# Denominators of a head closed at job 20 of the next, operand copies every fourth job, one maximum per score job

## The chip, the cores and the metric

One core of one Trainium2 chip. The metric is the device time of the program in microseconds (us). Before the change the median of three runs is 1336.96 us (1336.7 to 1340.86).

## The reference

One decoder layer with three branches, of which the change touches one: the attention of the 2048 prompt tokens. Eight heads; a head's key has 64 columns of its own and 32 rotated ones shared by all heads.

```python
def attend_prompt(q_abs, q_rope, ckv, krope, pos):
    ...
        s = mla_scores(qa_b, qr_b, ckv, krope)
        s = jnp.where(pos[None, :] <= qp_b[:, None], s, -jnp.inf)
        p = jax.nn.softmax(s, axis=-1).astype(ckv.dtype)
        return jnp.einsum('bhqk,bkr->bqhr', p, ckv)
```

All matrices are float32, and so are the results. Around the attention stand the projections, the pooling and the convolution branch ahead of it, the attention of 32 sample tokens and the gated output projection behind it.

## The kernel before

Four stages follow one another: projections (to about 400 us), the prompt's attention (`stage2`, 409 to 872 us), the samples' attention, the output. Only `stage2` is concerned.

**Jobs.** A head's 2048 queries are four groups of 512. Head 0 takes the groups in the order 0, 1, 2, 3, the others in the order 3, 2, 1, 0. A job (`units`) is one tile of 128 keys against one group: scores, transposed (keys on the partitions), exponentials, their sum, their product with the values. Group G has 4 (G + 1) jobs, a head 40, all heads 320. In heads 1 to 7, jobs 0 to 15 belong to group 3, 16 to 27 to group 2, 28 to 35 to group 1, 36 to 39 to group 0. The last four jobs of a group are diagonal: their tiles are 512, 384, 256 and 128 queries wide and get a mask.

**Precision.** The scores are made of three TensorE (PE) matmuls of split operands: leading part times leading part, and each leading part times the other's rest. The leading parts of head h + 2's operands are written by four copies on ScalarE (ACT) (`hi`, two of the queries, two of the keys, 1024 columns each), the rests by two subtractions on GpSimd (POOL) (`split`), after POOL has added the two halves of the rotation (`rotated`). The tables `ADD_AT`, `HI_AT` and `LO_AT` say ahead of which job each of them stands. `load_raw` on SyncE (SP) brings the next head's raw operands once `split` has read the last ones. Head 1's and head 2's operands are both made during head 0.

**Maxima.** Before a group's scores are computed, each query needs its row maximum. PE computes one matmul of leading parts per 128 queries and 512 keys (`maximum`, 40 a head), into one of three PSUM banks `mb`; VectorE (DVE) adds the mask on a diagonal one and reduces it; when a group is done, DVE reduces the partial maxima (`tops`), PE transposes them (`row`), ACT copies the row and sends it by DMA into the operand, where it is subtracted by the score matmul itself. Maxima run 30 jobs ahead of the scores.

**The order.** One list, `steps`, holds maxima, rows, scores, value batches and denominators in the order in which PE issues them. Each engine walks the same list and does its part, so the list sets the order on all of them. Per job n, `done` says how many maxima are paid for: in heads 1 to 7 a job counts 3 if it isn't diagonal and 1 if it is, scaled to 40 a head. A value batch (up to 8 jobs' products with the values) is issued three jobs after its last score job. The three banks `mb` go round over maxima, rows and denominators alike: whichever comes k-th waits until the (k - 3)-th has been read.

**Sums.** The exponentials of a group are added up on DVE (`run`; every diagonal job, and every third of the rest) and on POOL (the others). ACT starts a running sum by a copy (`begin`, two jobs after the group's first job for DVE) and takes it out (`take`, two jobs after the group's last). `denominators(h)` closes head h: four sums are reduced over the partitions by matmuls with ones, ACT copies the bank and sends it to DRAM. It stands at job 10 of head h + 1.

**Lines.** L1543 to L1549 `paid` and `done`; L1562 the place of the denominators; L1596 to L1602 the three tables; L1782 `bank`; L1803 the maximum's matmul, L1816 the row's transpose, L1839 to L1843 the scores, L1859 the values, L1871 the denominators (PE); L1913 the operand copies, L1925 the exponentials, L1933 `begin`, L1940 `take`, L1949 and L1951 the row's copy and DMA, L1959 and L1961 the denominators' copy and DMA, L1968 and L1973 the halves of the output (ACT); L2038 the mask, L2040 the reduction, L2059 the running sum (DVE); L1707 `rotated`, L1715 and L1717 `split` (POOL). Score job n needs the score bank of job n - 3, that is, its exponentials done; there are three (`BANKS`), and 20 buffers of exponentials (`RING`).

Of the kernel before, what the change touches and what calls it, by code (L numbers as in the profile page):

```python
# [1435 lines left out]
def stage2(nc, a, keep):  # L1436
# [7 lines left out]
    with ctx:  # L1444
# [34 lines left out]
        HU, U = len(units) // HEADS, len(units)  # L1479
# [9 lines left out]
        diagonals = {}  # L1489
# [16 lines left out]
        for g, (h, G) in enumerate(groups):  # L1506
            held = []
            for kt in range(TILES * (G + 1)):
                n = start_of[g] + kt
# [32 lines left out]

        paid = [0]  # L1543
        for n in range(HU, 2 * HU):
            paid.append(paid[-1] + (1 if n in diagonals else 3))
        steps, waiting, m = [], [], 0
        for n in range(U):
            done = n if n < HU else n // HU * HU + paid[n % HU] * HU // paid[HU]
            goal = min(U, done + min(LEAD, FIRST_LEAD + (n if n < 8 else 4 + n // 2)))  # L1549
            while m < goal:  # L1550
                steps.append(("max", m))
                m += 1
                if m == max_end[maxima[m - 1][0]]:
                    waiting.append((m + (5 if n > 8 else 0), n + (3 if n > 8 else 0), maxima[m - 1][0]))
                while waiting and (m >= waiting[0][0] or n >= waiting[0][1]):
                    steps.append(("row", waiting.pop(0)[2]))
            while waiting and n >= waiting[0][1]:
                steps.append(("row", waiting.pop(0)[2]))
            steps.append(("score", n))
            if n - LATE in batch_after:  # L1560
                steps.append(("value", batch_after[n - LATE]))
            if n % HU == 10 and n > HU:  # L1562
                steps.append(("den", n // HU - 1))
        steps += [("value", b) for n, b in batch_after.items() if n + LATE >= U]
        steps.append(("den", HEADS - 1))
# [29 lines left out]
        RAW_AT = {(0, 1): 2, **{(h, 3): h + 3 for h in range(HEADS - 3)}}  # L1595
        HI_AT, ADD_AT, LO_AT = {}, {}, {}  # L1596
        for h in range(1, HEADS):
            n = 8 if h == 1 else (h - 2) * HU + 26
            ADD_AT[n] = h
            for q in range(4):  # L1600
                HI_AT[n + 3 + 2 * q] = (h, q)
            LO_AT[n + 6], LO_AT[n + 11] = (h, 0), (h, 1)  # L1602

        with nc.Block() as block:
            @block.sync
# [1301 lines left out]
def build(nc, a):  # L2907

    with nc.sbuf_tensor("ident", [P, P], F32) as ident, nc.sbuf_tensor("rstd_all", [P, GROUPS * TILES + 1], F32) as rstd_all, \
            nc.sbuf_tensor("big", [P, 2 * KC, GROUP], F32R) as big:  # L2910
        keep = {"ident": ident, "rstd_all": rstd_all, "big": big,
                "landed": [nc.alloc_semaphore(f"landed{i}") for i in range(GROUPS)],
                "cleared": nc.alloc_semaphore("cleared")}
        stage1(nc, a, keep)

        nc.clear_and_free_semaphores(keep["stage1_sems"])
        nc.all_engine_barrier()
        with nc.sbuf_tensor("rden", [P, HEADS, GROUPS * TILES + 1], F32) as rden:
            keep |= {"rden": rden, "den_rows": nc.dram_tensor("DEN", (HEADS * GROUPS, GROUP), F32, kind="Internal").ap()}
            with nc.sbuf_tensor("shared", [P, 4 * D_MODEL], F32) as shared, nc.sbuf_tensor("q2a", [P, 2, SEQ], F32R) as q2a, \  # L2920
                    nc.sbuf_tensor("k2a", [P, 2, SEQ], F32R) as k2a, nc.sbuf_tensor("v2a", [P, SEQ // P, 2 * VDIM], F32R) as v2a:
                keep |= {"rows": shared[:, :], "den_t": shared[:, 4 * D_MODEL - P:]}
                keep |= {"q2a": q2a, "k2a": k2a, "v2a": v2a}
                sample_operands(shared, keep)
                stage2(nc, a, keep)
                with nc.sbuf_tensor("w_gate", [P, 2, KC, D_MIX], F32R) as w_gate, nc.sbuf_tensor("xraw0", [P, KC, P], F32) as xraw0:
                    keep |= {"w_gate": w_gate, "xraw0": xraw0}
                    stage3(nc, a, keep)
                    stage4(nc, a, keep)
# [102 lines left out]
```

## Time and profile before

| | |
|---|---|
| median of three runs | 1336.96 us |
| the profiled execution's own time | 1335.89 us |
| its span, first to last instruction | 1334.1 us |
| mean granted TensorE clock | 0.974 |
| PE busy over the span | 1243.7 us (93%) |
| DVE, ACT, POOL busy | 683.2, 521.8, 660.2 us |
| the prompt's attention | 409 to 872 us |

The rows further down come from three views. Windows: a stretch, its length in us, then the busy us (and count of instructions) of PE, PEld (TensorE's weight loads), DVE, ACT and POOL, the granted clock, the DMA engines' share, GB/s. Waits: who waited for whom, us in total, times, the longest. Timelines: start, duration, engine, line, operation, tiles and shapes, with equal neighbours merged (x2 is two of them) and the engine's idle time before an instruction in square brackets. The granted clock is given as a share: 1.00 is 2.4 GHz, 0.50 is 1.2 GHz.

### The profile page before, as it was taken

How to read it: one execution, taken by the hardware profiler on the slowest of the kernel's cores; microseconds unless marked ns; L12 is line 12 of the kernel's file. 1: busy time of each engine (PE TensorE's matmuls, PEld its weight loads, DVE VectorE, ACT ScalarE, POOL GpSimd, SP SyncE). 2: the span in 40 equal slices, each digit the busy share in tenths (PEclk: the TensorE clock that was granted, in tenths of full speed). 3: DMA queues.
4: the chain of work that ended last, by engine and by line, in shares of the span. 5: the costliest groups of instructions: out<-in, count | busy, mean ns of one | idle time of the engine just before them, and what ended most of it. 6: DMA issues, size and time to landing. Idle time of an engine off the chain costs nothing. (4 is left out here: it accounts for less than half of the span.)

```text
span 1334.1 us, 18961 instructions
## 1 busy us (share of the span) xinstructions
PE 1243.7 (93%) x6384; PEld 918.3 (69%) x6384; DVE 683.2 (51%) x1225; ACT 521.8 (39%) x1021; POOL 660.2 (49%) x597
## 2 busy tenths in 40 slices
PE   6997999989968899999999999998899999999998
PEld 5775877868746556665565666565788888888875
DVE  3586976867837666666575675233231312122122
ACT  6523333343125546564664655533331212122121
POOL 6436236262538876686866855469321222222212
PEclk9997999999988899999999999999899999999999
DMA  8458134260155330414324121782453232323121
GB/s 279 136 33 248 33 105 172 76 202 16 54 190 118 81 92 22 111 31 103 83 51 107 29 56 41 199 237 75 152 187 95 84 106 67 124 63 127 48 83 41
DMA packets 143047, 138.62 MB, mean 104 GB/s; under 512 B 57797, under 2 KB 113318, under 8 KB 141414
## 3 DMA queue, kind: packets, MB, share of 16 engines
q1 hardware_dynamic: 135654, 113.83, 30.3%
q0 software_dynamic: 4624, 14.93, 3.9%
q10 hardware_dynamic: 2672, 8.65, 2.2%
q8 instruction: 51, 0.84, 0.3%
q14 instruction: 46, 0.38, 0.1%
HBM read 99.95 MB, written 46.78 MB: 110 GB/s over the span
## 5 line engine op out<-in xcount | busy, mean ns | idle before, releaser
L2040 DVE TENSOR_REDUCE mx<-mb 128x1 f32<-128x512 f32 (+2 forms) x320 | 189.1, 607 | 91.3 <-PE mb L1803 83.9
L1925 ACT ACTIVATE prob<-sc 128x512 f32<-128x512 f32 (+1 forms) x320 | 163.7, 530 | 144.3 <-PE sc L1841 87.2
L2698 PE MATMUL m<-w_gate,q2a 128*128 128x512 f32 x768 | 180.9, 395 | 0.2 <-POOLq L2674 0.2
L994 DVE SCALAR_TENSOR_TENSOR acc<-aT,cols,acc 128x512 f32<-128x512 f32 x232 | 163.0, 751 | 8.5 <-DVE yn L1074 0.7
L2698 PEld LDWEIGHTS m<-w_gate,q2a 128*128 128x128 f32 x768 | 144.8, 190 | 30.2 <-POOLq L2674 0.5
L2870 DVE SCALAR_TENSOR_TENSOR shared<-m,rq,g_post 128x512 f32<-128x512 f32 x32 | 22.6, 747 | 253.3 <-POOL rq L2668 253.3
L1209 PE MATMUL mm<-big,w_in 128*128 128x512 f32 x576 | 138.4, 397 | 0.8 <-ACTq L708 0.5
L1731 POOL TENSOR_TENSOR acc_p<-acc_p,prob 128x512 f32<-128x512 f32 x80 | 102.3, 1279 | 69.3 <-ACT prob L1925 65.3
L1209 PEld LDWEIGHTS mm<-big,w_in 128*128 128x128 f32 x576 | 107.3, 188 | 27.0 <-issue 2.6
L2664 POOL TENSOR_TENSOR rq<-sq 128x1 f32<-128x1 f32 x16 | 3.1, 194 | 209.5 <-ACT junk L2804 209.5
L2804 ACT ACTIVATE junk<-m 128x512 bf16<-128x512 f32 x32 | 19.1, 597 | 214.0 <-PE m L2698 214.0
L2698 PE MATMUL m<-big,k2a 128*128 128x512 f32 x384 | 95.1, 397 | 1.6 <-issue 1.6
L2059 DVE TENSOR_TENSOR run<-run,prob 128x512 f32<-128x512 f32 (+3 forms) x136 | 75.2, 553 | 32.8 <-ACT prob L1925 28.3
L1201 PE MATMUL mm<-w_in,big 128*128 128x416 f32 x384 | 79.0, 362 | 10.8 <-POOL big L491 9.8
L2698 PEld LDWEIGHTS m<-big,k2a 128*128 128x128 f32 x384 | 71.8, 188 | 19.6 <-issue 2.8
L1201 PEld LDWEIGHTS mm<-w_in,big 128*128 128x128 f32 x384 | 72.7, 192 | 15.3 <-issue 12.2
L1859 PE MATMUL pv<-prob,v2a 128*64 128x512 f32 (+3 forms) x400 | 81.8, 547 | 0.4
L2698 PE MATMUL m<-w_out_b,k2a 128*128 128x512 f32 x288 | 70.8, 390 | 0.0
L2656 POOL TENSOR_TENSOR q2a<-xraw,q2a 128x1024 fp32r<-128x1024 f32 x15 | 36.3, 2423 | 58.3 <-ACT q2a L2792 58.3
L1859 PEld LDWEIGHTS pv<-prob,v2a 128*64 128x64 f32 x400 | 31.1, 140 | 45.8 <-issue 38.0
L2698 PEld LDWEIGHTS m<-w_out_b,k2a 128*128 128x128 f32 x288 | 54.1, 188 | 11.8
L2038 DVE TENSOR_TENSOR mb<-mb,mask 128x128 f32<-128x128 f32 x112 | 32.7, 292 | 51.6 <-PE mb L1803 50.8
(362 smaller groups left out, 2475.8 us busy)
## 6 DMA issues: line engine op xcount, KB each, us to landing
xraw<-in_xT SPq DMA_DIRECT2D x17, 512.0 KB, 4.0
LAT<-in_cache_ckv SPq DMA_DIRECT2D x128, 64.0 KB, 2.2
k2a<-Y SPq DMA_DIRECT2D x16, 512.0 KB, 4.9
shared<-in_x SPq DMA_DIRECT2D x16, 512.0 KB, 4.2
out_y<-shared SPq DMA_DIRECT2D x16, 512.0 KB, 2.9
xtok<-in_x ACTq DMA_DIRECT2D x14, 512.0 KB, 4.9
shared<-QT SPq DMA_DIRECT2D x7, 768.0 KB, 6.3
xT<-in_xT POOLq DMA_DIRECT2D x16, 256.0 KB, 4.7
```

Source lines behind the costliest of these rows:

```text
L994: dve.scalar_tensor_tensor(out, src, dw[:, c, k:k + 1], part, ALU.mult, ALU.add).then_inc(s["conv"], 1)
L1201: last = pe.matmul(bank[0:A.rows, 0:TOK_COLS], src[:, pw_, k, j * P:j * P + A.rows], w_in[:, px, k, 0:TOK_COLS], start=(k == 0 and q == 0) ...
L1209: last = pe.matmul(bank[:, :], w_in[:, pw_, k, c0:c0 + P], hT[:, px, k, :], start=(k == 0 and q == 0), stop=(k == KC - 1 and q == 2))
L1731: pool.tensor_tensor(acc_p[:, g % 2, :], src, prob[:, n % RING, :], ALU.add).then_inc(s["add_p"], 1)
L1859: ins = pe.matmul(pv[r:r + VDIM, q0:GROUP], vals[v_slot(h)][:, kt, :], prob[:, (start_of[g] + kt) % RING, q0:GROUP], start=(kt < 2), stop= ...
L1925: act.activation(prob[:, n % RING, q0:GROUP], sc[n % BANKS][:, q0:GROUP], ACT.Exp).then_inc(s["exp"], 1)
L2038: dve.tensor_tensor(block, block, mask[:, :], ALU.add).then_inc(s["masked"], 1)
L2040: dve.reduce_max(mx[:, g % 2, t % TILES, c:c + 1], mb[k % MAX_BANKS][:, 0:w], AXX).then_inc(s["max_out"], 1)
L2059: dve.tensor_tensor(out, out, prob[:, n % RING, q0:GROUP], ALU.add).then_inc(s["add_d"], 1)
L2656: pool.tensor_tensor(hT[:, b, 1, :, :], xraw[b][:, :, :], f32(hT[:, b, 0, :, :]), ALU.subtract).then_inc(s["split"], 1)
L2698: last = pe.matmul(out, w(pw_, k), x(px, k), start=(k == 0 and q == 0), stop=(k == n - 1 and q == 2))
L2870: dve.scalar_tensor_tensor(ot[0:n, b, c * GROUP:(c + 1) * GROUP], mm[2 + c][0:n, :], rq[0:n, b, 1:2], g_post[0:n, c * GROUP:(c + 1) * GROU ...
```

## The change

Three edits, all of them of places in the order. First, every job counts 1 in `paid`, so that `done` grows by one a job: in heads 1 to 7 exactly one maximum stands ahead of each score job. Second, the denominators of the last head stand at job 20 instead of 10. Third, for the operands of heads 2 to 7 the rotation stands at job 24 instead of 26 of the head two before, the four copies at jobs 27, 31, 35 and 39 instead of 29, 31, 33 and 35, and the two subtractions at jobs 32 and 41 (job 1 of the next head) instead of 32 and 37. Those of head 1 stay where they were. With the maxima the rows move too: in heads 1 to 7 they come at jobs 1, 9, 13 and 29 instead of 39, 8, 11 and 25.

```diff
--- before.py
+++ after.py
@@ -1542,7 +1542,7 @@
 
         paid = [0]
         for n in range(HU, 2 * HU):
-            paid.append(paid[-1] + (1 if n in diagonals else 3))
+            paid.append(paid[-1] + (1 if n in diagonals else 1))
         steps, waiting, m = [], [], 0
         for n in range(U):
             done = n if n < HU else n // HU * HU + paid[n % HU] * HU // paid[HU]
@@ -1559,7 +1559,7 @@
             steps.append(("score", n))
             if n - LATE in batch_after:
                 steps.append(("value", batch_after[n - LATE]))
-            if n % HU == 10 and n > HU:
+            if n % HU == 20 and n > HU:
                 steps.append(("den", n // HU - 1))
         steps += [("value", b) for n, b in batch_after.items() if n + LATE >= U]
         steps.append(("den", HEADS - 1))
@@ -1595,11 +1595,11 @@
         RAW_AT = {(0, 1): 2, **{(h, 3): h + 3 for h in range(HEADS - 3)}}
         HI_AT, ADD_AT, LO_AT = {}, {}, {}
         for h in range(1, HEADS):
-            n = 8 if h == 1 else (h - 2) * HU + 26
+            n, apart = (8, 2) if h == 1 else ((h - 2) * HU + 24, 4)
             ADD_AT[n] = h
             for q in range(4):
-                HI_AT[n + 3 + 2 * q] = (h, q)
-            LO_AT[n + 6], LO_AT[n + 11] = (h, 0), (h, 1)
+                HI_AT[n + 3 + apart * q] = (h, q)
+            LO_AT[n + 4 + apart], LO_AT[n + 5 + 3 * apart] = (h, 0), (h, 1)
 
         with nc.Block() as block:
             @block.sync
```

## Rows read from the trace of the kernel before

**Rows 1.** Windows by head: head 3.

```profile
592.00:648.00 56.00, 53.51 (x270) 34.28 (x269) 35.85 (x78) 32.33 (x63) 39.68 (x28) 1.00 0.31 74
```

**Rows 2.** Waits of PE, heads 1 to 6 (475 to 817 us).

```profile
PE sc L1839 <- ACT prob L1925: 6.6, 6, 1.3
PE mb L1803 <- DVE mx L2040: 4.7, 12, 0.4
PE mb L1803 <- ACT den L1959: 2.1, 6, 0.3
```

**Rows 3.** Timeline of PE, head 3, jobs 8 and 9.

```profile
601.33 0.40 PE L1841 MATMUL sc<-q2a,k2a 96*128 96x512 f32 x1
602.14 0.47 PE L1803 MATMUL mb<-k2b,q2b 96*128 96x512 f32 x1 [0.41 <-DVE mx L2040]
602.98 0.50 PE L1803 MATMUL mb<-k2b,q2b 96*128 96x512 f32 x1 [0.37 <-DVE mx L2040]
```

**Rows 4.** Timelines of PE, then ACT, head 3, job 11.

```profile
608.62 1.07 PE L1871 MATMUL mb<-acc,ones 128*32 128x512 f32 x8
...
609.78 0.27 PE L1816 MATMUL mb<-ident,top 128*4 128x128 f32 x1
610.40 0.50 PE L1803 MATMUL mb<-k2b,q2b 96*128 96x512 f32 x1 [0.35 <-ACT den L1959]
...
609.75 0.60 ACT L1959 ACTIVATE den<-mb 128x512 f32<-128x512 f32 x1 [4.01 <-PE mb L1871]
610.38 0.52 ACTq L1961 DMA_DIRECT2D DEN<-den  x1
```

**Rows 5.** Timeline of PE, head 3, job 36.

```profile
639.93 0.47 PE L1803 MATMUL mb<-k2b,q2b 96*128 96x512 f32 x1
641.67 0.47 PE L1839 MATMUL sc<-q2a,k2a 97*128 97x512 f32 x1 [1.26 <-ACT prob L1925]
```

**Rows 6.** Timeline of ACT, head 3, jobs 31 to 34.

```profile
635.81 1.05 ACT L1913 ACTIVATE big<-shared 96x1024 fp32r<-96x1024 f32 x1
...
639.47 0.60 ACT L1973 ACTIVATE odd<-pv 64x512 f32<-64x512 f32 x1
639.96 1.04 ACT L1913 ACTIVATE big<-shared 64x1024 fp32r<-64x1024 f32 x1
641.03 0.76 ACT L1925 ACTIVATE prob<-sc 128x384 f32<-128x384 f32 x2
```

**Rows 7.** Timeline of DVE, head 3, around jobs 8 and 9.

```profile
600.52 0.69 DVE L2059 TENSOR_TENSOR run<-run,prob 128x512 f32<-128x512 f32 x1
601.11 0.29 DVE L2038 TENSOR_TENSOR mb<-mb,mask 128x128 f32<-128x128 f32 x1
601.44 0.56 DVE L2040 TENSOR_REDUCE mx<-mb 128x1 f32<-128x384 f32 x1
601.91 0.29 DVE L2038 TENSOR_TENSOR mb<-mb,mask 128x128 f32<-128x128 f32 x1
602.24 0.69 DVE L2040 TENSOR_REDUCE mx<-mb 128x1 f32<-128x512 f32 x1
```

**Rows 8.** Timelines of PE, ACT and POOL, head 0, jobs 30 to 32.

```profile
455.87 0.40 PE L1839 MATMUL sc<-q2a,k2a 97*128 97x512 f32 x1
...
456.80 0.40 PE L1839 MATMUL sc<-q2a,k2a 97*128 97x512 f32 x1
...
462.51 0.80 PE L1839 MATMUL sc<-q2a,k2a 97*128 97x512 f32 x1 [4.29 <-ACT prob L1925]
...
460.78 1.06 ACT L1913 ACTIVATE big<-shared 96x1024 fp32r<-96x1024 f32 x1 [4.57 <-POOL shared L1707]
...
456.22 4.52 POOL L1707 TENSOR_TENSOR shared<-shared 32x2048 f32<-32x2048 f32 x1 [5.96 <-DMA shared<-QT]
```

**Rows 9.** Windows right after job 36 of heads 2 and 5.

```profile
585.90:589.20 3.30, 3.30 (x11) 1.54 (x12) 1.14 (x3) 1.37 (x4) 3.30 (x5) 0.50 0.02 5
...
756.60:759.80 3.20, 3.20 (x11) 1.62 (x12) 1.17 (x3) 1.39 (x4) 3.20 (x5) 0.50 0.00 0
```

## The prediction

> **What bounds the kernel now.** The change touches the attention of the prompt alone, so I read that stretch: eight heads, from 409 to 872 us, 40 jobs each (a job is one 128-key tile's scores against up to 512 queries). First the windows by head: in head 3 PE is busy 53.51 of 56 us, DVE 35.85, ACT 32.33, POOL 39.68 [rows 1]. PE sets the pace and no other engine is full; what can be won is the time in which PE waits. Then the waits of PE in heads 1 to 6: for exps (6.6 us, 6 times), for maxima (4.7, 12 times), for the copied denominators (2.1, 6 times) [rows 2]. 12 and 6 over six heads say that these are the same places in every head, so I looked them up in the timeline of head 3. A wait of PE has to be read from start to start, since a matmul's drawn end runs past the start of the next: one maximum and three score matmuls of 512 columns take 0.93 us, 0.233 each (the two PE lines at 455.87 and 456.80 in [rows 8]).
>
> - Job 9 has two maxima. The score matmul before them starts at 601.33, so they were due at 601.56 and 0.23 later; they start at 602.14 and, instead of 602.37, at 602.98 [rows 3]: 0.58 + 0.61 = 1.19 us.
> - Job 11: after the denominators (1.07 us of PE) come a 128-wide maximum, a row transpose and a maximum that needs the denominators' bank. ACT's copy frees it at 610.35, PE starts at 610.40, 0.62 after the transpose; 0.35 of that is drawn as idle [rows 4]. Matmuls overlap, so I take nearly all of it, 0.6 us.
> - Job 36: its maximum starts at 639.93, its scores at 641.67 [rows 5]. 1.74 less 0.23 for the maximum is 1.5; 1.26 is drawn as idle; I take 1.4 us.
>
> **The change, part by part.** Written out job by job, the new order of heads 1 to 7 has exactly one maximum in front of every score job; before, wide jobs got up to two and the 16 diagonal ones about every second one. The instructions are the same, only their places differ.
>
> *Maxima.* Why does DVE hold PE at job 9? Jobs 3 to 9 hold ten maxima, six of them with a mask addition, and at 600.52 comes an addition to the running sum; the 384-wide reduce ends at 602.00, the 512-wide at 602.93 [rows 7], and with three banks PE starts its next maxima 0.14 and 0.05 after those ends [rows 3]. Afterwards jobs 3 to 9 hold seven maxima. DVE's work is at most 7 x 0.69 + 5 masks x 0.33 + 2 additions x 0.59 (start to start, [rows 7]) = 7.7 us, less for the narrow ones; PE takes 7 x 0.93 = 6.5. DVE ends up 1.2 us behind, one to two maxima; the ring lets it be three, two while a row sits in it. The batch of value matmuls behind job 10 (from 602.98 + 2 x 0.93 = 604.8 to 608.62 in [rows 3, 4], 3.7 us of PE) clears it. I take the wait as gone: -1.19 x 6 (heads 1 to 6; head 7 deals hardly any maxima) = **-7.1** (bounds 0 and -7.1).
> On diagonal jobs DVE gets the load instead: jobs 12 to 18 bring it seven maxima (5 x 0.69, two narrow ones with masks, 1.2) and five additions (0.59 twice, and by width 0.44, 0.3, 0.15), 6.7 us, against 5.6 us of PE. That is 1.1 us behind at the end, within the ring, and a value batch follows: cost 0 if so. The row copies move with the maxima (from jobs 39, 8, 11, 25 to 1, 9, 13, 29); each copies on ACT and issues a DMA there, as the denominators do in 0.52 [rows 4], nearly 1 us together. At job 13 that puts exps 13 so late that job 16 waits some 0.15: **+0.9** over six heads (0 to 3).
>
> *Denominators, from job 10 to 20.* Same eight matmuls, same copy of 0.60, same DMA issue of 0.52 [rows 4]. Two score jobs and two maxima now lie between the matmuls and the maximum that needs the bank, 1.8 us, where a narrow maximum and a transpose did. But ACT comes to the copy behind exps 19, the even half, the start of a running sum, exps 20 and the odd half (each 0.5 to 0.6, as in [rows 6]): with exps 19 starting 1.3 us after the batch (a job of 0.93 and a drawn length of 0.4) the copy ends near 4.6; PE wants the bank near 4.8 (jobs 19 and 20 take 1.9, the denominators 1.07, the two jobs 1.8). Gone, if closely: -0.6 x 6 = **-3.6** (bounds -3.6 and +3: with copy and issue, 1.1, wholly late, half a microsecond worse per head than today). The matmuls also wait for POOL's sums of the last head; those have ten jobs more, so nothing there.
>
> *Leading parts, every fourth job.* The operands of head h+2 are copied by four ACT instructions of 1.05 us, before at jobs 29, 31, 33 and 35, now at 27, 31, 35 and 39. In head 3 the chain on ACT is: copy at 635.81, exps 31, even half, running sum, exps 32, odd half at 639.47, copy at 639.96, exps 33 from 641.03 [rows 6]; PE's job 36 needs the bank of exps 33 and starts at 641.67 [rows 5]. Without the copy at 33, exps 33 starts 1.05 earlier, and the chain begins 0.17 earlier still, because job 31 has one maximum, not a second of 384 columns. Exps 33 then ends near 640.3, and PE is there at 640.2 to 640.3. The copy at 27 falls into the value batch before it, where ACT idles, that at 35 is off the chain of job 36, that at 39 lies beside the batch ahead of job 39. -1.3 x 5 (heads 1 to 5) and -0.3 in head 6, which copies nothing and waits for ACT's halves and sums alone: **-6.8** (0 to -7.3).
> POOL's rotation moves from job 26 to 24 and its second low part from 37 to 41. The raw loads on SP wait for that low part, so they go four jobs later, at 56 us / 40 = 1.4 us a job 5.6 us, and are wanted 23 jobs (32 us) after: hidden in heads 1 to 5. The Y stores queued behind them on SP are waited for two groups later only.
> *Head 0* is the exception: POOL's rotation waited 5.96 us for the raw load and ended at 460.74, the first copy ran at once, and PE stood 4.29 us at job 32 [rows 8]. The load comes no earlier now, but ACT stops before exps 27, not 29, so PE runs dry at job 30. It restarts at the same moment, about 462.5, with two jobs more to do: 2 x 0.93 and an extra maximum, **+2.2** (0 to 4.4, if both ran at the lower clock).
>
> *The clock.* Of the five job-36 waits, those of heads 2, 4 and 5 are followed by a stretch with the granted clock at 0.50, 1.2 GHz for 2.4, with PE busy all through [rows 9], the first and the last of the three. Each is 3.3 us or a little more and loses half, 1.7. Without the wait I expect none: -3 x 1.7 = **-5.1** (0 to -5.1).
> The rule that speaks against this: the Trainium skill, "TensorE: Matmul & The Clock Gate", section "A second HAM failure mode: psum-queue depth-cycling", says that small idles between groups of matmuls that cycle through PSUM banks can be enough to swing the clock. By that rule the small waits that stay could go on lowering it, and the 5.1 would not come. The trace agrees in part: head 3 had the same 1.26 us wait and its clock stayed at 1.00 [rows 1, 5].
>
> **Sum.** -7.1 + 0.9 - 3.6 - 6.8 + 2.2 - 5.1 = -19.5. The profiled execution took 1335.89 us (span 1334.1), so 1316.4; the median of the three runs, 1336.96, lies 1.1 above it: **1317 us**. Everything behind the attention starts earlier and is unchanged.
>
> **Rivals.**
> - *The clock does not come back, or head 0 costs double.* Three stretches at half clock remain, or PE does the two late jobs and what follows at 1.2 GHz. For: head 3 against heads 2, 4, 5 shows that the wait alone does not decide. Against: job 36's is the longest wait of heads 1 to 6, 1.3 us at most [rows 2], and every such stretch but head 0's stands right behind one. 1317 + 5 to 8: 1322 to 1325.
> - *Slower: the wait moves to the diagonal jobs.* If DVE's additions there wait for exps, which they do ahead of the next maximum in its queue, the three banks fill at jobs 14 to 18 and 33 to 38, twice a head. Price: 1.5 us each without any slack, 18 us in six heads, with job 36 no better and the clock as it is; job 9 and the denominators are still won: 1337 + 18 + 2.2 - 10.7 = 1346. It decides once DVE is three maxima, 2 us, behind; my sums have 1.1 to 1.2. Against: DVE is idle 20 of 56 us in head 3 [rows 1].
> - *No effect: one wait makes room for another.* ACT's chain of exps, halves, sums and rows reaches job 36 as late as before, and the denominators' copy stands behind it at job 21. Only job 9 is won, and head 0 takes part of it: 1337 - 7.1 + 2.2 = 1332.
>
> **How the numbers follow.** Forecast (1310 to 1321) 0.70; clock or head 0 worse (1321 to 1329) 0.14; no effect (1329 to 1338) 0.09; slower 0.07. For 8 in 10 the range takes in nearly the whole second case: 1310 to 1328. A measurement of this kernel can tell 0.3%, 4 us, from no change. Faster by more (under 1333): the first two cases and nearly half of the third, 0.88; within it 0.06; slower by more 0.06, the second rival but for its mildest form.
>
> **What would show it.** In the changed kernel PE's waits for maxima at job 9 and for the denominators' copy should be gone from its list of waits, the one for exps reduced to one long one in head 0 at job 30, and heads 1 to 5 some 3 us shorter, without a clock of 0.50. Waits of PE for maxima at jobs 14 to 18 would speak for the second rival, waits for exps at job 36 and for the copy at job 23 for the third. I am wrong if ACT's row copies cost more than their 1 us, or if POOL with its low part at job 41 falls so far back that exps wait for probability buffers.

## The result

| | before | after |
|---|---|---|
| median of eight runs, us | 1339.72 (1336.7 to 1343.54) | 1330.1 (1326.82 to 1333.57) |
| after : before | | 0.9917 (0.9889 to 0.9946) |
| the profiled execution, us | 1335.89 | 1327.97 |
| its span, us | 1334.1 | 1326.2 |
| mean granted TensorE clock | 0.974 | 0.974 |

The kernel is faster, by about half of what was forecast, and its time lies outside the forecast range. The forecast was 20 us of gain; the medians give 9.6, the ratio 11.1 (7.2 to 14.9).

Cut at the first score matmul of each head, as PE's timeline shows it, and behind head 7 at the end of its denominators' copy, the two profiled executions differ like this (us):

| | stage 1 | head 0 | heads 1 to 6, one by one | their sum | head 7 | rest |
|---|---|---|---|---|---|---|
| before | 408.8 | 66.7 | 58.8 57.4 55.9 57.4 57.4 54.9 | 341.8 | 55.2 | 461.6 |
| after | 415.5 | 69.6 | 57.0 54.1 54.0 54.1 54.1 53.0 | 326.3 | 55.4 | 459.4 |

The attention, all that the change touches, gained 12.4 us; stage 1, whose instructions are the same, happened to take 6.7 longer. So the attention is read by itself from here on.

Windows of the kernel after, heads 3 and 6, then all of heads 1 to 6 (columns as in [rows 1]):

```profile
596.10:650.20 54.10, 53.32 (x272) 33.98 (x270) 36.02 (x78) 31.91 (x63) 41.41 (x28) 1.00 0.33 79
758.40:811.40 53.00, 52.96 (x271) 34.01 (x269) 35.90 (x78) 28.59 (x59) 33.70 (x27) 1.00 0.23 54
...
485.10:811.40 326.30, 321.61 (x1619) 204.06 (x1617) 217.97 (x469) 188.32 (x374) 237.17 (x158) 1.00 0.31 71
```

Head 3 takes 54.1 instead of 56.0 us [rows 1] for nearly the same PE work, 53.3 us against 53.5. In heads 1 to 6 the granted clock is 1.00 throughout; nothing answers to [rows 9]. Head 6, which has no operands to copy, is down to its PE work, 53.0. So heads 1 to 5 still lose about 1.1 us each, and the waits of PE say to whom (heads 1 to 6; us in total, times, longest):

```profile
PE sc L1839 <- ACT prob L1925: 3.9, 10, 0.5
PE mb L1816 <- DVE mx L2040: 0.8, 1, 0.8
```

The maxima and the denominators' copy of [rows 2] are gone. The waits for exps (exponentials) are not: there are ten, two in each of heads 1 to 5. (The 0.8 is the first row of head 1; it is in every kernel.) Timeline of PE after, head 3: a maximum that answers to [rows 3], the denominators [rows 4], the value batch ahead of job 27, jobs 30 and 36 [rows 5]:

```profile
606.62 0.40 PE L1803 MATMUL mb<-k2a,q2a 96*128 96x512 f32 x1
606.85 0.40 PE L1839 MATMUL sc<-q2a,k2a 97*128 97x512 f32 x1
...
623.28 1.06 PE L1871 MATMUL mb<-acc,ones 128*32 128x512 f32 x8
624.28 0.50 PE L1803 MATMUL mb<-k2b,q2b 96*128 96x512 f32 x1
...
629.83 3.65 PE L1859 MATMUL pv<-prob,v2a 128*64 128x512 f32 x16
633.41 0.50 PE L1803 MATMUL mb<-k2b,q2b 96*128 96x512 f32 x1
...
635.97 0.40 PE L1803 MATMUL mb<-k2b,q2b 96*128 96x512 f32 x1
636.83 0.50 PE L1839 MATMUL sc<-q2a,k2a 97*128 97x512 f32 x1 [0.46 <-ACT prob L1925]
...
643.10 0.47 PE L1803 MATMUL mb<-k2b,q2b 96*128 96x512 f32 x1
643.88 0.47 PE L1839 MATMUL sc<-q2a,k2a 97*128 97x512 f32 x1 [0.32 <-ACT prob L1925]
```

The maximum of 606.62 runs into its scores without idle time (job 10 now has one, as every job), the denominators of 623.28 into the next maximum. Job 36 has shrunk from 1.5 us to 643.88 - 643.10 - 0.23 = 0.55. But job 30 now waits: 636.83 - 635.97 - 0.23 = 0.63. Before, its scores followed 0.23 behind its maximum:

```profile
633.71 0.40 PE L1803 MATMUL mb<-k2b,q2b 96*128 96x512 f32 x1
633.94 0.39 PE L1839 MATMUL sc<-q2a,k2a 97*128 97x512 f32 x1
```

ACT's timeline of the kernel after shows where the new wait comes from (head 3, jobs 26 to 37; answers to [rows 4, 6]):

```profile
625.18 0.60 ACT L1959 ACTIVATE den<-mb 128x512 f32<-128x512 f32 x1
...
629.93 0.38 ACT L1925 ACTIVATE prob<-sc 128x256 f32<-128x256 f32 x1 [0.23 <-PE sc L1843]
635.56 1.06 ACT L1913 ACTIVATE big<-shared 96x1024 fp32r<-96x1024 f32 x1 [5.24 <-POOL shared L1707]
...
637.15 0.25 ACT L1949 ACTIVATE top_row<-mb 4x128 fp32r<-4x128 f32 x1
637.44 0.58 ACTq L1951 DMA_DIRECT2D q2b<-top_row  x1
...
639.59 1.06 ACT L1913 ACTIVATE big<-shared 96x1024 fp32r<-96x1024 f32 x1
...
643.25 0.77 ACT L1925 ACTIVATE prob<-sc 128x384 f32<-128x384 f32 x2
```

The copy at job 27 starts at 635.56, 5.24 us after exps 26 (those of 629.93) have ended, because it waits for POOL's rotation. Exps 27 stand behind it, and PE's job 30 waits for them. Then the row of job 29 takes ACT from 637.15 to 638.02, so that the copy of job 31 starts at 639.59, and the chain up to exps 33, at 643.25, is late for job 36. POOL's timeline around the rotation (`shared`), first before (with one line of ACT), then after:

```profile
627.33 1.27 POOL L1731 TENSOR_TENSOR acc_p<-acc_p,prob 128x512 f32<-128x512 f32 x1
628.68 4.55 POOL L1707 TENSOR_TENSOR shared<-shared 32x2048 f32<-32x2048 f32 x1
...
633.34 1.05 ACT L1913 ACTIVATE big<-shared 96x1024 fp32r<-96x1024 f32 x1
```

```profile
629.62 1.27 POOL L1731 TENSOR_TENSOR acc_p<-acc_p,prob 128x512 f32<-128x512 f32 x1
630.96 4.56 POOL L1707 TENSOR_TENSOR shared<-shared 32x2048 f32<-32x2048 f32 x1
```

In both kernels the rotation follows directly on the same addition, 1.35 and 1.34 us after its start. Moving it from job 26 to job 24 moved it past nothing. The ACT line, of the kernel before, is its first copy, at job 29: it starts 0.11 us after the rotation's end at 633.23, so it could have come 0.11 us earlier at most.

Head 0, timelines of PE, ACT and POOL after (answers to [rows 8]):

```profile
468.23 0.80 PE L1839 MATMUL sc<-q2a,k2a 97*128 97x512 f32 x1 [5.88 <-ACT prob L1925]
...
466.64 1.06 ACT L1913 ACTIVATE big<-shared 96x1024 fp32r<-96x1024 f32 x1 [8.01 <-POOL shared L1707]
...
462.12 4.49 POOL L1707 TENSOR_TENSOR shared<-shared 32x2048 f32<-32x2048 f32 x1 [5.44 <-DMA shared<-QT]
```

As forecast, the raw load comes late, POOL's rotation after it, and PE waits at job 30 instead of 32: 5.88 us drawn instead of 4.29. A stretch at a granted clock of 0.50 (1.2 GHz) surrounds the restart in both kernels: it ends 3.9 us after the restart before (466.4) and 8.1 us after it now (476.3).

### The profile page after: what moved, and what is told of

It reads as the page before. It is cut to its first block and busy times, and to the rows that moved or that the text cites. A ratio compares the mean times of both kernels' runs of the same rounds, so it can differ in the third digit from the quotient of the medians.

```text
span 1326.2 us, 18961 instructions
## 1 busy us (share of the span) xinstructions
PE 1243.2 (94%) x6384; PEld 919.4 (69%) x6384; DVE 684.2 (52%) x1225; ACT 520.1 (39%) x1021; POOL 662.1 (50%) x597
## 5 line engine op out<-in xcount | busy, mean ns | idle before, releaser
L2040 DVE TENSOR_REDUCE mx<-mb 128x1 f32<-128x512 f32 (+2 forms) x320 | 191.9, 608 | 121.6 <-PE mb L1803 114.9
L2656 POOL TENSOR_TENSOR q2a<-xraw,q2a 128x1024 fp32r<-128x1024 f32 x15 | 36.3, 2423 | 57.6 <-ACT q2a L2792 57.6
L2698 PEld LDWEIGHTS m<-w_out_b,k2a 128*128 128x128 f32 x288 | 54.1, 188 | 11.8
L1731 POOL TENSOR_TENSOR acc_p<-prob 128x512 f32<-128x512 f32 x24 | 30.7, 1280 | 56.7 <-ACT prob L1925 37.4
```

The costliest lines, as they stand in the source:

```text
L1731: pool.tensor_tensor(acc_p[:, g % 2, :], src, prob[:, n % RING, :], ALU.add).then_inc(s["add_p"], 1)
L2040: dve.reduce_max(mx[:, g % 2, t % TILES, c:c + 1], mb[k % MAX_BANKS][:, 0:w], AXX).then_inc(s["max_out"], 1)
L2656: pool.tensor_tensor(hT[:, b, 1, :, :], xraw[b][:, :, :], f32(hT[:, b, 0, :, :]), ALU.subtract).then_inc(s["split"], 1)
L2698: last = pe.matmul(out, w(pw_, k), x(px, k), start=(k == 0 and q == 0), stop=(k == n - 1 and q == 2))
```

## The experiments

What has to be explained: where the missing 7 us of the attention went, and whether each term of the sum was real. The theory after the traces: the rotation stands on POOL at the end of the stretch in which POOL is busy, so the first copy comes after the value batch instead of inside it; that costs a wait at job 30 and a part of job 36's gain. Rivals: the row of job 29 alone delays ACT; the denominators at job 20 load ACT; the terms were mis-sized one by one. The first three kernels make one edit each on the kernel before; the later ones change the kernel after. All compute everything. Each ratio below is to the kernel before, timed in the same group of runs; the kernel before had medians of 1341.4 to 1342.12 us in the three groups, so times of different groups are compared by their ratios. The same cut by head, of each one's profile (us); the last two columns give the stretches at a granted clock of 0.50:

| | head 0 | heads 1 to 6, one by one | their sum | half clock in heads 1 to 6 | half clock in head 0 |
|---|---|---|---|---|---|
| before | 66.7 | 58.8 57.4 55.9 57.4 57.4 54.9 | 341.8 | 3 x 3.4 | 6.8 |
| maxima alone | 72.2 | 57.4 54.4 57.3 57.6 57.6 52.8 | 337.2 | 3 x 6.8 | 3.4, 6.8 |
| denominators alone | 73.7 | 58.7 57.4 55.9 57.4 57.4 54.9 | 341.7 | 3 x 3.4 | 13.7, 6.8 |
| copies alone | 75.5 | 58.5 55.6 55.6 55.6 55.6 54.9 | 335.8 | none | 2.2, 10.2, 13.7 |
| after | 69.6 | 57.0 54.1 54.0 54.1 54.1 53.0 | 326.3 | none | 10.2 |
| after, once more | 73.5 | 57.0 54.1 54.1 54.1 54.1 53.0 | 326.4 | none | 3.4, 10.2 |
| after, rotation at 20 | 70.0 | 55.9 53.0 53.1 53.0 53.0 53.0 | 321.1 | none | 10.2 |
| that, and head 0's copies later | 66.8 | 56.0 53.0 53.0 53.0 53.0 53.0 | 321.1 | none | 6.8 |
| rotation at 20, denominators at 10 | 71.3 | 55.8 52.8 52.9 52.8 52.8 52.9 | 320.0 | none | 2.1, 13.7 |
| all three | 61.0 | 55.8 52.8 52.9 52.8 52.8 52.8 | 319.9 | none | none |

**Maxima alone** (on the kernel before).

```diff
-            paid.append(paid[-1] + (1 if n in diagonals else 3))
+            paid.append(paid[-1] + (1 if n in diagonals else 1))
```

> The kernel before with the first edit alone: one maximum per job; denominators at job 10 and the operand copies at jobs 29, 31, 33, 35 as before. Theory: the waits at job 9 (1.19 us a head) and, because two score jobs now lie behind the denominators even at job 10, also those at job 11 (0.6) go in heads 1 to 6; job 36 keeps 1.1 to 1.4 us in heads 1 to 5; no wait at job 30; head 0 as before, 66.7 us. Heads 1 to 6 some 10.7 us shorter than before (341.8 to 331), more by up to 5 if the stretches at half clock go. Rival (the denominators had to be moved): the wait for their copy stays, 0.6 a head, and heads 1 to 6 gain only some 7.

Measured 1338.88 us, ratio 0.9979 (0.9951 to 1.0007). Waits of PE in heads 1 to 6, the timeline of job 36 in head 3, and the window behind it:

```profile
PE sc L1839 <- ACT prob L1925: 6.3, 5, 1.3
...
639.00 0.47 PE L1803 MATMUL mb<-k2b,q2b 96*128 96x512 f32 x1
640.74 0.76 PE L1839 MATMUL sc<-q2a,k2a 97*128 97x512 f32 x1 [1.26 <-ACT prob L1925]
...
640.40:647.00 6.60, 6.26 (x18) 3.85 (x20) 3.55 (x8) 3.52 (x8) 6.60 (x5) 0.50 0.07 17
```

The waits for maxima are gone, and so are those for the denominators' copy, though the denominators stand at job 10. Job 36 still waits 640.74 - 639.00 - 0.23 = 1.51, and now three heads (3, 4 and 5) run at 1.2 GHz for 6.8 us behind it, not 3.4. What that costs can be read from the heads themselves: 57.3, 57.6 and 57.6 against 54.4 in head 2, which has no such stretch, 9.3 us; before it was 57.4 three times against 55.9 in head 3, 4.5 us. The heads gained 4.6; without the extra 4.8 it would be 9.4. Head 0 was not as before: a row's DMA held PE in it (last section) and a second stretch at half clock came.

**Denominators alone** (on the kernel before).

```diff
-            if n % HU == 10 and n > HU:
+            if n % HU == 20 and n > HU:
```

> The kernel before with the second edit alone: denominators at job 20. Theory: with two maxima at job 21 right behind them their bank is wanted early, the wait shrinks from 0.6 to some 0.3 a head; job 9 keeps its 1.19; heads 1 to 6 shorter by 1 to 2 us, all in all not to be told from before. Rival: the wait is all of the denominators' place, it goes, -3.6 us.

Measured 1336.39 us, ratio 0.996 (0.9934 to 0.9986). The waits of PE in heads 1 to 6, then ACT's copy and the maximum that needs its bank, head 3:

```profile
PE sc L1839 <- ACT prob L1925: 6.6, 6, 1.3
PE mb L1803 <- DVE mx L2040: 4.7, 12, 0.4
...
629.54 0.60 ACT L1959 ACTIVATE den<-mb 128x512 f32<-128x512 f32 x1
...
629.67 0.40 PE L1841 MATMUL sc<-q2a,k2a 96*128 96x512 f32 x1
630.19 0.51 PE L1803 MATMUL mb<-k2b,q2b 96*128 96x512 f32 x1
```

The wait for the copy (2.1 in [rows 2]) is off the list, yet the heads are as long as before, 341.7 against 341.8, and not the 1 to 2 us shorter that were expected. Laid beside the kernel before, matmul by matmul, PE is 0.58 us ahead where the wait was, and loses 0.50 of it behind the denominators' new place: 0.10, 0.29 and 0.11 from start to start. The copy is reached behind exps 19, the even half, the running sum, exps 20 and the odd half, ends at 630.14, and the maximum starts at 630.19. It is the same wait in another place, too thinly spread for the list. That the timed runs are 0.4% below the kernel before is not explained by anything in these heads; it stays open.

**Copies alone** (on the kernel before).

```diff
-            n = 8 if h == 1 else (h - 2) * HU + 26
+            n, apart = (8, 2) if h == 1 else ((h - 2) * HU + 24, 4)
...
-                HI_AT[n + 3 + 2 * q] = (h, q)
-            LO_AT[n + 6], LO_AT[n + 11] = (h, 0), (h, 1)
+                HI_AT[n + 3 + apart * q] = (h, q)
+            LO_AT[n + 4 + apart], LO_AT[n + 5 + 3 * apart] = (h, 0), (h, 1)
```

> The kernel before with the third edit alone: copies at 27, 31, 35, 39. Theory: PE's wait at job 36 falls from 1.5 to some 0.5 us in heads 1 to 5, a new wait of some 0.6 comes at job 30, because the first copy waits for POOL's rotation, which does not start earlier; head 0 is 2 to 3 us longer, its wait standing at job 30. Net -2 us without the clock, -7 with it. Rival (the copies are an edit without a price in heads 1 to 5): no wait at job 30, job 36 free, -7 us without the clock, -12 with it, against +2.2 in head 0.

Measured 1335.3 us, ratio 0.9959 (0.9927 to 0.9991). The waits of PE in heads 1 to 6, then POOL's rotation and ACT's first copy in head 2:

```profile
PE mb L1803 <- DVE mx L2040: 4.8, 12, 0.4
PE sc L1839 <- ACT prob L1925: 4.0, 11, 0.4
PE mb L1803 <- ACT den L1959: 2.1, 6, 0.3
...
576.60 1.27 POOL L1731 TENSOR_TENSOR acc_p<-acc_p,prob 128x512 f32<-128x512 f32 x1
577.95 4.53 POOL L1707 TENSOR_TENSOR shared<-shared 32x2048 f32<-32x2048 f32 x1
...
582.52 1.06 ACT L1913 ACTIVATE q2b<-shared 96x1024 fp32r<-96x1024 f32 x1 [4.47 <-POOL shared L1707]
```

Again the copy waits for a rotation that starts as soon as the addition ahead of it ends. The two waits of the kernel after are here too, 0.58 at job 30 and 0.56 at job 36 of head 2, with the rows still at jobs 39, 8, 11 and 25 and the denominators at 10: neither the row of job 29 nor the denominators at job 20 is needed for them. The heads gained 6.0, of which 4.5 is the clock (above): a head without a half-clock stretch went from 55.9 to 55.6. All the waits for maxima and denominators, 0.6 us each, are still there. Head 0 grew by 8.8 us, where 2 to 3 were expected; 26.1 us of it ran at half clock against 6.8 before.

**Rotation at job 20** (on the kernel after). One edit: the rotation of heads 3 to 7 four jobs earlier, ahead of two additions to the exponentials' sum, one closing of it and one addition of the output's halves.

```diff
-            ADD_AT[n] = h
+            ADD_AT[n if h < 3 else n - 4] = h
```

> The changed kernel with POOL's rotation for heads 3 to 7 at job 20 instead of 24, ahead of two of its additions; nothing else moves. Theory (the copy at job 27 is late because POOL is): the copy runs inside the value batch ahead of job 27, PE's wait at job 30 (0.6) goes and that at job 36 (0.56) falls to 0.3 or less in heads 1 to 5, 3 to 5 us less than the changed kernel in heads 1 to 6 (326.3 to 322). Rival (ACT is simply overloaded there by the row and four copies): both waits stay within 0.2 us of what they are, or POOL's additions, now later, hold the exponentials.

Measured 1321.11 us, ratio 0.9859 (0.9808 to 0.9909). Timelines of POOL, ACT and PE in head 3:

```profile
617.05 1.28 POOL L1731 TENSOR_TENSOR acc_p<-acc_p,prob 128x512 f32<-128x512 f32 x1 [2.81 <-ACT prob L1925]
618.40 4.60 POOL L1707 TENSOR_TENSOR shared<-shared 32x2048 f32<-32x2048 f32 x1
...
623.84 0.38 ACT L1925 ACTIVATE prob<-sc 128x256 f32<-128x256 f32 x1 [0.23 <-PE sc L1843]
624.12 1.04 ACT L1913 ACTIVATE big<-shared 96x1024 fp32r<-96x1024 f32 x1
628.22 0.28 ACT L1925 ACTIVATE prob<-sc 128x128 f32<-128x128 f32 x1 [3.05 <-PE sc L1843]
...
636.22 0.47 PE L1803 MATMUL mb<-k2b,q2b 96*128 96x512 f32 x1
636.72 0.47 PE L1839 MATMUL sc<-q2a,k2a 97*128 97x512 f32 x1
```

The rotation runs from 618.40 to 623.00; the copy of job 27 starts at 624.12, right behind exps 26, in a stretch in which ACT waits 3.05 us for PE anyway. Job 30 no longer waits, and job 36 waits 636.72 - 636.22 - 0.23 = 0.27. The waits for exps, 3.9 us in ten after, are off the list, and the heads are 5.2 us shorter still: 341.8 - 321.1 = 20.7 in all, where the prediction's terms for them make 21.7.

**And head 0's copies later.** The copies of head 2, made in head 0, at jobs 35, 36, 39 and 43 instead of 27, 31, 35 and 39, their rests at 40 and 45 instead of 32 and 41, so that exps stand ahead of them while the raw load is under way. (One line more: lines from 1603 on are one higher here.)

```diff
-                HI_AT[n + 3 + apart * q] = (h, q)
-            LO_AT[n + 4 + apart], LO_AT[n + 5 + 3 * apart] = (h, 0), (h, 1)
+                HI_AT[(35, 36, 39, 43)[q] if h == 2 else n + 3 + apart * q] = (h, q)
+            at = (40, 45) if h == 2 else (n + 4 + apart, n + 5 + 3 * apart)
+            LO_AT[at[0]], LO_AT[at[1]] = (h, 0), (h, 1)
```

> The kernel of e4_rot20 with head 2's operands copied later in head 0: the four copies at jobs 35, 36, 39 and 43 (after the raw load has landed) instead of 27, 31, 35, 39, their low parts at 40 and 45 instead of 32 and 41. Theory: head 0's long wait of PE is ACT standing ahead of exps 27 for POOL's rotation, which waits for the raw load; with the copies behind the load PE does not wait at jobs 30 to 32, no stretch at half clock follows, and head 0 falls from 70.0 to 61 to 63 us, the other heads as in e4_rot20 (321.1 for heads 1 to 6). Rival (the load itself, or POOL's late additions, hold PE): head 0 stays above 67, or a wait of several us comes at another job.

Measured 1316.14 us, ratio 0.98 (0.9756 to 0.9845). The waits of PE in head 0:

```profile
PE sc L1840 <- DMA q2a<-top_row: 2.8, 1, 2.8
```

The long wait for exps is gone. Head 0 took 66.8 us all the same, not the expected 61 to 63: in this execution a row's DMA held PE in job 12 for 2.8 us, and 6.8 us at half clock followed. Three kernels without this edit have a wait for that DMA at the same job (last section).

**Rotation at 20, denominators at 10** again (on the kernel with the rotation at 20).

```diff
-            if n % HU == 20 and n > HU:
+            if n % HU == 10 and n > HU:
```

> The kernel of e4_rot20 with the denominators back at job 10. Theory: once maxima come one per job, the place of the denominators is worth nothing: two score jobs lie between them and the maximum that needs their bank at job 10 as at job 20; heads 1 to 6 stay within 1 us of 321.1, no wait for the copy. Rival (the low part at job 41 delays POOL's sums so that the denominators had to move): PE waits for POOL or for the copy at job 10 or 11, 0.5 to 3 us a head, 3 to 18 us in all.

Measured 1318.05 us, ratio 0.983 (0.9789 to 0.9872). The waits of PE in heads 1 to 6:

```profile
PE mb L1816 <- DVE mx L2040: 0.8, 1, 0.8
```

The list holds only the wait of every kernel: nothing comes back at job 11, and the heads are 1.1 us shorter than with the denominators at 20. With the maxima dealt one a job and the rotation at 20, the second edit of the change is worth nothing or costs a little.

**The kernel after, once more**, beside the last two.

> The changed kernel itself, timed beside the others on one chip. Expected: heads 1 to 6 at 326.3 us as in its first profile; time 0.99 of before, 4 to 6 us above e4_rot20 and e6_den10, 11 to 14 above e5_head0.

Measured 1322.93 us, ratio 0.988 (0.9834 to 0.9925). Heads 1 to 6 repeat to 0.1 us. Stage 1 took 403.8 us here against 415.5 in the first profile of the same kernel, more than the whole difference between the two spans, 1319.6 and 1326.2. Its median stands 4.9 us above the kernel with the denominators at 10, as expected, and 6.8 above the one with head 0's copies later, where 11 to 14 were expected.

**All three**: rotation at 20, head 0's copies later, denominators at 10.

> The kernel of e5_head0 with the denominators back at job 10. Theory: head 0 again without a wait at jobs 30 to 32; where the row's DMA of job 12 (3.1 us late in e5_head0, on time in half of the profiles) lands in time and no stretch at half clock falls into head 0, it takes 60 to 63 us, else up to 67; heads 1 to 6 at 320 us as in e6_den10; in all 0 to 2 us less than e5_head0's 1316. Rival (head 0 stays near 67 whatever waits, because the raw load's lateness comes back elsewhere): head 0 at 66 or more with the row in time.

Measured 1309.83 us, ratio 0.977 (0.9741 to 0.98): faster than the kernel before, and than the kernel after, whose two ratios are 0.9917 (0.9889 to 0.9946) and 0.988 (0.9834 to 0.9925). Its median is 6.3 us under that of the kernel with head 0's copies later, where 0 to 2 were expected, but the two were timed in different groups. Windows of head 0 and of heads 1 to 6:

```profile
409.00:469.90 60.90, 58.04 (x290) 38.08 (x290) 44.94 (x87) 34.68 (x64) 48.77 (x31) 1.00 0.45 100
469.90:789.80 319.90, 318.91 (x1618) 204.86 (x1618) 217.55 (x469) 191.46 (x376) 244.18 (x161) 1.00 0.32 73
```

Both run at 1.00, and in heads 1 to 6 PE is busy 318.91 of 319.9 us. 341.8 - 319.9 + 66.7 - 61.0 = 27.6 us of the attention are won, in one profile of each kernel. The 5.7 of them in head 0 are one execution without the late DMA and without half clock against one with 6.8 us of half clock.

## Why the prediction was wrong, and what was right in it

*The waits of the kernel before* were read rightly: places and sizes. All that were said to go, at jobs 9 and 11, went.

*Maxima*, -7.1 + 0.9, and *denominators*, -3.6. Together -9.8; the maxima alone gave 9.4, apart from the clock, and the denominators alone 0.1. So the size was nearly right and the owner wrong: the 3.6 belongs to the first edit. It moves the row's transpose from job 11 to 13 and leaves one maximum a job, so that two score jobs already lie between the denominators at job 10 and the maximum that needs their bank. Each wait was costed against the kernel before, not against the kernel with the other edits in it. The wait at job 16, 0.15 us, did not come. So waits of 7.1 + 3.6 = 10.7 went, and the heads got 9.4 shorter; where the rest is was not followed up.

*Copies*, -6.8: the step that failed. "The copy at 27 falls into the value batch before it, where ACT idles" took it that the copy is free to start when ACT comes to it. It needs the rotation, and that was said to move "from job 26 to 24" without a look at POOL's queue: between those two jobs POOL has nothing to do [the POOL rows above], so in time it moved by nothing. The value batch ahead of job 27 runs from 629.83 to 633.41 in head 3 after; the rotation ends at 635.52. The copy lies behind the batch, and exps 27 behind the copy. The new wait of 0.63 at job 30 and the 0.55 left at job 36 leave 0.3 us a head of the 1.5 that job 36 cost before. Measured with the copies alone, apart from the clock: 6.0 - 4.5 = 1.5 us instead of 6.8. With the rotation four jobs earlier the heads are 5.2 shorter still, 6.7 together: the term had the right size for a copy that does run inside the batch. The row that should have been read is ACT's first copy in the trace of before, 633.34, beside the rotation that ends at 633.23: there was no room to move it forward unless the rotation moved.

*Head 0*, +2.2: right in kind and place. The drawn wait grew from 4.29 to 5.88, the head by 2.9. That the size fits is partly luck: the prediction had PE restart at the same moment and took the two late jobs at full clock, but PE restarted 52.7 us into the head instead of 53.7, and ran at half clock for 8.1 us from there instead of 3.9. Between the profiles of one kernel head 0 moves by more than all this (69.6 and 73.5).

*The clock*, -5.1: it came, 4.5 us by the heads (57.4 against 55.9, three times), and from the copies' edit, as reasoned. Of ten profiles, only the three with the 1.5 us wait at job 36 (before, maxima alone, denominators alone) have half-clock stretches in heads 1 to 6. "Copies alone" kept every wait of 0.6 us for maxima, denominators and exps, up to five a head, at 1.00. So the rule that was weighed against it (the Trainium skill, "TensorE: Matmul & The Clock Gate", section "A second HAM failure mode: psum-queue depth-cycling") did not decide here: waits of that size did not swing the clock in heads 1 to 6 of any run.

*The rivals.* Nothing of the slower one was seen: no wait for maxima at jobs 14 to 18 after. The third, that ACT's chain reaches job 36 as late as before, was the nearest: the chain was late, by 0.55 instead of 1.5, but the cause was POOL, which it did not name. The measured time, 1330.1, lies in the span that was given to this rival (1329 to 1338, at 0.09), though the denominators' wait, which it let stay, went.

*The account.* The forecast, 1317, missed the median by 1330.1 - 1317 = 13.1 us. 2.8 of it is the kernel before, 1336.96 in three runs and 1339.72 in eight. Of the other 10.3, 6.2 is in heads 1 to 6 (21.7 - 15.5; nearly all of it the copies, 6.8 - 1.5 = 5.3), 0.7 in head 0, 0.2 in head 7; 3.2 is left, less than the interval of the ratio, which is 3.8 us either way.

## What to carry to other kernels

An instruction moved up in an order moves in time only past what stands between on its own engine: before a move is costed, read that engine's queue between the two places, and then the same for whoever feeds the moved instruction. Cost each edit against the kernel with the other edits in it; two edits may remove the same wait, and the second is then free to stay undone. When a wait shrinks less than expected, look for a new one a few steps earlier on the same chain: job 30 was to be found in the list of waits at once, by its count: ten, two a head, where there had been six, one a head.

## What was not expected of the hardware

The granted clock behind the 1.5 us wait is not the same from kernel to kernel: the same wait was followed by 3.4 us at 1.2 GHz in three heads of the kernel before and by 6.8 us in three heads with the maxima alone, and by none in the other two heads of either. The wait is the same, the heads are not: 2, 4 and 5 before, 3, 4 and 5 with the maxima alone. What decides between them was not found.

A row's DMA of head 0 (job 12, `top_row` into the operand) held PE for 1.15 to 3.08 us in four of ten profiles (maxima alone, denominators alone, after once more, head 0's copies later) and not at all in the others, in kernels that don't differ there. With that and the half-clock stretches head 0 took 61.0 to 75.5 us. Why it is late was not tried.

Stage 1, the same instructions in all, took 403.8 to 415.5 us in ten profiles; in the profile of before it took 408.8. Windows of it, after and after once more, the longest and the shortest:

```profile
0.00:415.50 415.50, 363.48 (x1623) 288.05 (x1623) 281.70 (x453) 152.73 (x295) 189.10 (x258) 0.94 0.42 125
```

```profile
0.00:403.80 403.80, 358.06 (x1623) 284.44 (x1623) 283.19 (x452) 152.33 (x295) 187.34 (x258) 0.96 0.43 129
```

The granted clock is 0.94 and 0.96. These 12 us are as much as the change itself brought. Single executions of one kernel lie up to 17 us apart (1330.18 to 1347.12 in 29 runs of the kernel before, with mean granted clocks of 0.976 and 0.968); whether it is this stage that makes them differ was not shown.
